# An encoder layer's history half: the last SSM state as a weighted sum of chunk inputs in place of scans, and small constants packed into three loads

### Which function is being tuned?

```python
def s5_mixer(u, h0_re, h0_im, lam_re, lam_im, log_step, b_re, b_im, c_re, c_im, d_skip, w_glu, b_glu):
    # u (B, L, 512): 32 groups of 16 channels, each drives one complex state of 64 dimensions
    dt = jnp.exp(log_step)[:, None]
    mag = jnp.exp(lam_re * dt)
    ab_re, ab_im = mag * jnp.cos(lam_im * dt), mag * jnp.sin(lam_im * dt)      # a = exp(lambda dt)
    ...
    _, _, hr, hi = lax.associative_scan(combine, (a_re, a_im, bu_re, bu_im), axis=1)   # h[t] = a h[t-1] + Bb u[t]
    y = einsum(hr, c_re) - einsum(hi, c_im) + d_skip * u
    y = gelu(y); y = y * sigmoid(y @ w_glu + b_glu)
    return y, hr[:, -1], hi[:, -1]

def trunk_layer(x, attn, ...):
    q, k, v, u = split(x @ w_in)
    h = layer_norm(DN_ALPHA * x + concat(attn(q, k, v), s5_mixer(u, ...)) @ w_out)
    f = (silu(g) * up) @ w_down                     # g, up = split(h @ w_gate_up)
    return layer_norm(DN_ALPHA * h + f)
```

### What does the change do?

The last state of each history strip is no longer scanned: it is a sum over the strip's 64 chunks of the chunk inputs S[n], each weighted by a to the power 8(63 - n), taken from a table T3 (magnitude times cosine and sine, made by GpSimd). The four strips' sums are folded with a to the power 512 (p512). The history is cut into eight steps, each of one channel tile and two of its four row groups, over all four strips at once: TensorE does 32 matmuls of 256 columns, VectorE four products and one reduction. All steps stand behind strip 3. The first two are between strip 4's transposes, four between its first projections, and the last two behind the convolution tables. The table Wst is filled between the projections of strip 2. Xb, which Wst is made of, is expanded by GpSimd instead of VectorE, and a second operation (times 1.0) is added to that form and to Bm's. xb of strip 2 is made by ScalarE instead of GpSimd. The bias and gain rows are scaled on ScalarE after strip 3 instead of after strip 0, w_out is loaded behind the history's end, and the loads are in another order. Three packed arrays (`ssm16`, `consts`, `bc`) take the place of fifteen small ones. Not shown below are the declarations, the host's packing, and waits on `s_mm` and `s_fr` that count from strip 4 now.

```diff
+CONSTS = (("gcol", 6 * KT), ("flag", 1), ("hbias", 1), ("dcol", 4), ("bglu", 4), ("sink", 8), ("emask", 4))
+NCONST = sum(n for _, n in CONSTS)
+CONST_AT = {name: sum(n for _, n in CONSTS[:i]) for i, (name, _) in enumerate(CONSTS)}
...
-TP_SEQ += [("cache",)] + [("wst", g) for g in range(8)]
-TP_SEQ += [("x", _s, g) for _s in range(2, 6) for g in range(4)]
+TP_SEQ += [("cache",)] + [("x", 2, g) for g in range(4)] + [("wst", g) for g in range(8)]
+TP_SEQ += [("x", _s, g) for _s in range(3, 6) for g in range(4)]
...
+            T3 = tb("T3", [128, 16, 3, NC], F32)
+            Rh = tb("Rh", [128, 2, 16 * NPREV], F32)
+            p512 = tb("p512", [128, 2, 16], F32)
...
-                for dst, src in ((lamr, "lamr"), (lami, "lami"), (dtt, "lstep"), (kvec, "kvec")):
-                    sp.dma_start(out=dst[:], in_=dr[src]).then_inc(p_ssm, 16)
+                sp.dma_start(out=ssm16[:], in_=dr["ssm16"]).then_inc(p_ssm, 16)
                 for t in range(4):
                     load_x(t)
-                for dst, src in ((Bqr, "bqr"), (Bqi, "bqi"), (Cqr, "cqr"), (Cqi, "cqi")):
-                    sp.dma_start(out=dst[:], in_=dr[src]).then_inc(p_bc, 16)
-                sp.dma_start(out=emask[:], in_=dr["emask"]).then_inc(p_em, 16)
-                for dst, src in ((gcol, "gcol"), (flag, "flag"), (hbias, "hbias"), (dcol, "dcol"), (bglu, "bglu")):
-                    sp.dma_start(out=dst[:], in_=dr[src]).then_inc(p_cn, 16)
-                sp.dma_start(out=sinkexp[:], in_=dr["sink"]).then_inc(p_sk, 16)
-                for t in range(4, 8):
+                sp.dma_start(out=consts[:], in_=dr["consts"]).then_inc(p_cn, 16)
+                sp.dma_start(out=bc[:], in_=dr["bc"]).then_inc(p_bc, 16)
+                for t in range(4, 16):
                     load_x(t)
                 sp.dma_start(out=b0f, in_=dr["gbc"][1, 0:64, :]).then_inc(p_g, 16)
                 sp.dma_start(out=G0a[:], in_=dr["gbc"][0]).then_inc(p_g, 16)
                 sp.dma_start(out=Hs[:, 0], in_=dr["st_re"]).then_inc(c_st, 16)
                 sp.dma_start(out=Hs[:, 1], in_=dr["st_im"]).then_inc(c_st, 16)
+                for t in range(16, 20):
+                    load_x(t)
                 for sq in range(4):
                     sp.dma_start(out=dr["kwin_s"][sq, 0:64, :], in_=dr["ck"][sq, 64:128, :]).then_inc(w_o, 16)
                     sp.dma_start(out=dr["vwin_s"][sq, 0:64, :], in_=dr["cv"][sq, 64:128, :]).then_inc(w_o, 16)
-                for t in range(8, 24):
+                for t in range(20, 24):
                     load_x(t)
                 for s in range(NPREV, NSTRIP):
...
-                def states_pair(k, parts=(0, 1)):
-                    P, half = k // 2, k % 2
-                    if parts[0] == 0:
-                        if k == 0:
-                            pe.wait_ge(tp_ev, TP_AT[("wst", 7)] + 1)
+                def history(h):
+                    ct, pair = h // 2, h % 2
+                    if h == 0:
+                        pe.wait_ge(tp_ev, TP_AT[("wst", 7)] + 1)
                         for n in range(4):
-                            wait_acc_free(pe, ("proj", 2 * P + 1, n))
-                        if k > 0:
-                            pe.wait_ge(s_fr, k)
-                    for i in parts:
-                        ct = 2 * half + i
-                        uc = chunks(uprev[:, ct, P * 1024:(P + 1) * 1024])
-                        for comp in range(2):
-                            col = (i * 2 + comp) * 2 * NC
-                            for r in range(T):
-                                for jj in range(4):
-                                    ins = pe.matmul(BIG[:, jj, col:col + 2 * NC],
-                                                    lhsT=Wst[jj * 32:(jj + 1) * 32, ct, T - 1 - r, comp, :],
-                                                    rhs=uc[jj * 32:(jj + 1) * 32, :, r], start=r == 0, stop=r == T - 1,
-                                                    tile_position=(jj * 32, 0), skip_group_check=True)
-                        if i == 1:
-                            ins.then_inc(s_mm, 1)
+                            wait_acc_free(pe, ("proj", NPREV - 1, n))
+                    if h >= 2:
+                        pe.wait_ge(hh_fr, h - 1)
+                    uc = chunks(uprev[:, ct, :])
+                    for comp in range(2):
+                        col = comp * NPREV * NC
+                        for r in range(T):
+                            for jj in (2 * pair, 2 * pair + 1):
+                                ins = pe.matmul(BIG[:, jj, col:col + NPREV * NC],
+                                                lhsT=Wst[jj * 32:(jj + 1) * 32, ct, T - 1 - r, comp, :],
+                                                rhs=uc[jj * 32:(jj + 1) * 32, :, r], start=r == 0, stop=r == T - 1,
+                                                tile_position=(jj * 32, 0), skip_group_check=True)
+                    ins.then_inc(hh_mm, 1)
...
-                def pair_turning(k, nxt):
-                    transposes("x", nxt, (0, 1))
-                    states_pair(k, (0,))
-                    transposes("x", nxt, (2,))
-                    states_pair(k, (1,))
-                    transposes("x", nxt, (3,))
                 def states_turning(s, nxt):
                     transposes("x", nxt, (0, 1))
                     transposes("x", s)
                     proj(s, range(4))
                 cache_tr()
-                state_tables()
-                pair_turning(0, 2)
-                proj(2, range(4))
-                pair_turning(1, 3)
+                transposes("x", 2)
+                for n in range(4):
+                    proj(2, (n,))
+                    state_tables((2 * n, 2 * n + 1))
+                transposes("x", 3)
                 proj(3, range(6))
-                pair_turning(2, 4)
-                proj(4, range(4))
+                transposes("x", 4, (0, 1))
+                history(0)
+                transposes("x", 4, (2,))
+                history(1)
+                transposes("x", 4, (3,))
+                for n in range(4):
+                    proj(4, (n,))
+                    history(2 + n)
                 conv_tables()
-                states_pair(3)
-                proj(4, range(4, 10))
+                history(6)
+                proj(4, (4, 5))
+                history(7)
+                proj(4, range(6, 10))
                 states_turning(4, 5)
...
+                act.wait_ge(d_mag, 2)
+                act.activation(out=magS[:], in_=magS[:], func=AF.Exp).then_inc(a_mag, 1)
...
-                    if s == 0:
-                        act.wait_ge(p_g, 32)
-                        act.mul(out=b0f, in_=b0f, mul=ALPHA).then_inc(a_b0, 1)
-                        act.mul(out=G0a[:], in_=G0a[:], mul=ALPHA).then_inc(a_b0, 1)
+                        if s == 2:
+                            ev_state_tables((2 * n, 2 * n + 1))
                     if s == 1:
-                        ev_state_tables()
+                        ev_cache()
+                        ln0(2)
+                act.wait_ge(p_g, 32)
+                act.mul(out=b0f, in_=b0f, mul=ALPHA).then_inc(a_b0, 1)
+                act.mul(out=G0a[:], in_=G0a[:], mul=ALPHA).then_inc(a_b0, 1)
                 ev_tT("x", 4)
...
+                    dv.tensor_tensor(out=magS[:], in0=lam[:].unsqueeze(2).broadcast_to([128, 16, NC + 1]),
+                                     in1=kvec[:, SLOT0:].unsqueeze(1).broadcast_to([128, 16, NC + 1]),
+                                     op=ALU.mult).then_inc(d_mag, 1)
...
+                    dv.tensor_tensor(out=p512[:, 0], in0=magS[:, :, NC], in1=cosT[:, :, NC], op=ALU.mult)
+                    dv.tensor_tensor(out=p512[:, 1], in0=magS[:, :, NC], in1=sinT[:, :, NC], op=ALU.mult).then_inc(d_tab, 1)
...
-                def states_prev(k):
-                    P, half = k // 2, k % 2
-                    js = slice(8 * half, 8 * half + 8)
-                    S = BIG[:].rearrange("p a (c b q n) -> p c b a q n", c=2, b=2, q=2)
-                    own.settle()
+                def history(h):
+                    ct, pair = h // 2, h % 2
+                    own.settle()
+                    dv.wait_ge(hh_mm, h + 1)
                     for comp in range(2):
-                        if P > 0:
-                            own.did(dv.tensor_copy(out=pair_slots(M, comp, 0)[:, :, 0], in_=Hc[:, comp, js]))
-                    dv.wait_ge(s_mm, k + 1)
-                    for buf, tab in ((M, cosT), (G, sinT)):
+                        prod = M[:, comp, 0:1024].rearrange("p (a q b n) -> p a q b n", a=2, q=NPREV, b=2)
+                        for b_ in range(2):
+                            S = BIG[:, 2 * pair:2 * pair + 2, b_ * NPREV * NC:(b_ + 1) * NPREV * NC]
+                            tab = T3[:, 4 * ct + 2 * pair:4 * ct + 2 * pair + 2, 1 - comp + b_, :]
+                            ins = dv.tensor_tensor(out=prod[:, :, :, b_, :], in0=S.rearrange("p a (q n) -> p a q n", n=NC),
```

(194 more changed lines are left out.)

58 lines of the change are left out of this document (22 added, 36 removed).

### What did one profiled run look like?

The page is one execution under the profiler, slowest core; times in us unless marked ns, Lnnn a source line. Parts: engine busy times, 40 slices in busy tenths (PEclk is TensorE's granted clock), DMA queues, the critical chain, the costliest instruction groups (busy, mean ns, idle before and its releaser), DMA issues. The chain is left out here.

```text
span 1067.8 us, 21629 instructions; the slowest of 8 cores (1059.0 to 1067.8 us)
## 1 busy us (share of the span) xinstructions
PE 930.3 (87%) x8196; PEld 518.2 (49%) x8196; DVE 537.4 (50%) x984; ACT 376.5 (35%) x565; POOL 286.7 (27%) x255
## 2 busy tenths in 40 slices
PE   0588788788888988686859999999999999999996
PEld 0244445435435536444435565445555445655542
DVE  6989885655755855646122232542223363223264
ACT  4656435454464474364132231211122112113120
POOL 3265230250322230411100023431004142012242
PEclk9987687998998998896789999999999999999998
DMA  9945434831803503218559995218855424855021
GB/s 205 238 127 79 100 41 97 143 60 63 196 2 120 145 1 124 86 36 219 107 124 229 240 219 97 79 57 177 181 99 84 83 72 120 171 102 102 15 66 79
DMA packets 47348, 122.39 MB, mean 115 GB/s; under 512 B 8400, under 2 KB 20432, under 8 KB 47248
## 3 DMA queue, kind: packets, MB, share of 16 engines
q0 software_dynamic: 16592, 45.91, 27.8%
q1 hardware_dynamic: 30656, 75.10, 22.5%
HBM read 142.84 MB, written 30.10 MB: 162 GB/s over the span
## 5 line engine op out<-in xcount | busy, mean ns | idle before, releaser
L1855 PE MATMUL BIG<-d_hT,d_wgu 128*128 128x256 bf16 (+1 forms) x1376 | 232.7, 328 | 6.2 <-DVE d_actT L1958 6.2
L1855 PEld LDWEIGHTS BIG<-d_hT,d_wgu 128*128 128x128 bf16 x1376 | 135.4, 98 | 96.5 <-issue 7.1
L1867 PE MATMUL d_down<-d_wdn,d_actT 128*128 128x512 bf16 x792 | 171.4, 379 | 0.0
L1958 DVE TENSOR_TENSOR d_actT<-BIG,d_sgq 128x512 bf16<-128x512 f32 (+1 forms) x88 | 49.0, 558 | 167.8 <-PE BIG L1855 156.2
L1867 PEld LDWEIGHTS d_down<-d_wdn,d_actT 128*128 128x128 bf16 x792 | 77.5, 98 | 92.8
L1855 PE MATMUL ACC<-d_hT,d_wgu 128*128 128x256 bf16 (+1 forms) x688 | 118.0, 325 | 0.5 <-DVE d_actT L1958 0.5
L1886 ACT ACTIVATE d_sgq<-BIG 128x512 bf16<-128x512 f32 (+1 forms) x88 | 43.0, 490 | 169.3 <-PE BIG L1855 160.6
L1983 POOL DMA_DIRECT2D d_wgu<-w_gate_up x62 | 33.0, 533 | 255.0 <-PE BIG L1855 172.3
L541 PE MATMUL ACC<-tT,w_inb 128*128 128x512 bf16 (+1 forms) x288 | 75.8, 423 | 21.0 <-ACT tT L913 7.3
L1855 PEld LDWEIGHTS ACC<-d_hT,d_wgu 128*128 128x128 bf16 x688 | 67.2, 98 | 44.8 <-issue 1.0
L523 PE MATMUL TP<-identb,xb 128*128 128x128 bf16 x416 | 37.7, 248 | 45.5 <-ACT xb L884 29.9
(11 more groups left out here) (204 smaller groups left out, 1345.3 us busy)
## 6 DMA issues: line engine op xcount, KB each, us to landing
d_wgu<-w_gate_up POOLq DMA_DIRECT2D x66, 512.0 KB, 9.0
z_sc<-xr SPq DMA_DIRECT2D x18, 512.0 KB, 4.8
d_r1q<-z_sc SPq DMA_DIRECT2D x18, 512.0 KB, 16.4
xt<-xprev SPq DMA_DIRECT2D x16, 512.0 KB, 17.1
xt<-xmain SPq DMA_DIRECT2D x16, 512.0 KB, 6.6
xr<-xmain SPq DMA_DIRECT2D x16, 512.0 KB, 12.2
y_main<-d_yo SPq DMA_DIRECT2D x16, 512.0 KB, 2.6
wdn_bf<-w_down POOLq DMA_DIRECT2D x11, 512.0 KB, 11.6
```

What stands on the lines that cost most here:

```text
L1855: ins = pe.matmul(gu_bank(u, g)[:, 0:cn], lhsT=wgu[b][:, kt, g * 128:(g + 1) * 128], rhs=hT[p % 2][:, kt, c0:c0 + cn], start=kt == 0, stop ...
L1867: ins = pe.matmul(dnb[h][:], lhsT=actT[:, j, n * 128:(n + 1) * 128], rhs=wdn[:, j, h * 512:(h + 1) * 512], start=j == 0, stop=j == NJ - 1)
L1958: dv.tensor_tensor(out=actT[:, j, c0:c0 + cn], in0=gu_bank(u, 1)[:, 0:cn], in1=sgq[u % 2][:, 0:cn], op=ALU.mult).then_inc(am, 1)
```

### What were the times without the change?

| | |
|---|---|
| median of 3 runs | 1069.02 us (1067.68 to 1069.04) |
| profiled execution, slowest core's span | 1067.8 us |
| TensorE busy | 930.3 us (87%) |
| VectorE, ScalarE, GpSimd busy | 537.4, 376.5, 286.7 us |
| history scans on VectorE (L1355), 16 of 520 elements | 19.0 us |
| 0 to 100 us, VectorE busy in each 20 us | 10.9, 17.3, 19.5, 17.4, 19.2 us |
| 100 to 180 us, VectorE busy in each 20 us | 18.3, 17.3, 16.6, 10.2 us |
| 0 to 100 us, TensorE busy in each 20 us | 0.0, 9.4, 14.3, 16.0, 18.7 us |
| 100 to 180 us, TensorE busy in each 20 us | 15.5, 15.9, 18.1, 19.1 us |
| granted TensorE clock in each 20 us from 40 to 180 us | 0.83, 0.80, 0.76, 0.76, 0.66, 0.74, 0.74 |

### Did it help?

Change in run time: +7.5%.

The changed kernel took 1152.26 us against 1068.35 us: a ratio of 1.0753, 95% interval 1.0720 to 1.0785, so 80 us slower. The direction was forecast, the size was not: 1097 us was predicted, with 1112 us as the upper bound. The profiled execution spans 1148.2 us on its slowest core, 80.4 us more than before; strip 5's turning (the transposes of its xb on TensorE), the last point the prediction timed, starts 71.5 us later than in the earlier trace rows.

A forecast was written before the change was run, and what follows sets the result against it. TensorE's order of work was taken to set the time up to strip 5's turning and to bound the kernel behind it: 1069 + 32 (later start of strip 5's turning) - 4 (higher clock) = 1097 us, range 1078 to 1112.

The forecast's parts named there:

- strip 5's turning: TensorE's transposes of strip 5's xb: claimed to start near 195 us instead of 162.5, TensorE idle some 16 us.
- VectorE's saving: VectorE loses 16 scans (19.0 us) and half of the rotations, claimed to be work in TensorE's shadow.
- the two waits: TensorE waiting for xb: 17 us of GpSimd and ScalarE work before strip 4, some 16 us idle before strip 5.
- TensorE's own history work: 512 matmuls of 128 columns become 256 of 256; claimed to stay at 7.4 us for a quarter.
- strip 4's turning: TensorE's transposes of strip 4's xb: claimed to start near 117 us instead of 115.1.
- its first four projection groups: Strip 4's projections on TensorE behind its turning: claimed 24.5 us together with four eighths of the history.
- strip 3's projection: On TensorE, without its half of the history: claimed to end near 99 us instead of 113.
- the small waits that were to go: On TensorE's path: ScalarE's gain-load wait after strip 0 (3.3 us), gaps between state tables, some load queueing, claimed removed.
- VectorE's and GpSimd's work from the last history matmul to strip 5's xb: Claimed 5.3 us last step, about 5 us fold, then 14.5 us for strip 5's statistics, roots, clears and xb.
- perhaps 4 us of a higher clock: Behind strip 5's turning, order unchanged and TensorE-bound: claimed little comes back, perhaps 4 us.

### Why was the prediction too low?

The kernel got 80 us slower, where 28 were forecast. Two causes make up most of it: two new waits of TensorE for xb (the kernel took 37 us less without them) and history matmuls on two of four row groups (29 us less with four). It was said that VectorE's saving would be worth nothing, that the two waits would cost some 32 us, and that TensorE's own history work would take as long as before. The first two held; the third is the step that failed: it took 59.1 us, not 30.4.

**Main cause of the miss: two row groups of TensorE idle during the history.** The history's matmuls use 32 of the 128 rows each, one of four row groups. The kernel before swept over all four row groups, 512 matmuls of 128 columns in 30.4 us. The changed one has 256 of 256 columns, as many columns in all, but only two row groups between two pieces of full-array work, and took 59.1 us. The prediction multiplied matmuls by columns and kept 7.4 us for a quarter of the history; it was 14.8. With the sweeps of the changed kernel put back over all four groups, still at 256 columns, the history took 29.6 us and the kernel 1121.3 us, 29 us less than the 1150.0 us of the changed one. A slot (one matmul in each of the groups that work, side by side) lasts 237 ns at 128 columns (30.4 us over 128 slots) and 462 ns at 256, 1.8 ns per column whether two groups or four work in it.

The Trainium skill, TensorEngine Tiling (Array Packing), Key Properties, says that different tiles of the array can load weights and multiply in parallel. The trace agrees: twice the groups, the same 7.4 us. The Trainium skill, TensorE: Matmul & The Clock Gate, Part 3, gives 3.07 times for four row groups of matmuls of 512 columns; from two groups to four, 2.0 times was measured here.

**Why a column costs 1.8 ns.** The chunk inputs read every eighth bf16 value, 16 bytes apart. With neighbouring columns instead, the same 32 matmuls took 3.60 us at a granted clock of 0.50 and 1.92 at 1.00, where the stepped read took 7.39 us at clocks from 0.50 to 0.88. The slow read is the same in the kernel before, so it did not cause the loss, but it is what the idle groups were multiplied with. The Trainium skill, SBUF — State Buffer, Door 1: The DMA port swizzle, names 16-byte lines and a penalty for each access that enters a new one; the factor of 2 to 4 between the two reads is in line with that.

**The larger cause, forecast: the two waits for xb.** GpSimd makes strip 4's xb behind the bias rows, and those wait for a row that ScalarE now scales after strip 3: 17 us forecast, 17.02 measured. Strip 5's layer norm stands behind the whole history on VectorE: 16 us forecast, 15.22 measured. With strip 4's roots and xb put ahead of the bias rows, and strip 5's layer norm ahead of the last two history steps, the kernel took 1112.7 us, 37 us less than the changed one. That is 5 more than the two waits; a load of w_out moved too, and where the 5 us come from was not isolated.

**The sum at strip 5's turning** (the transposes of its xb), forecast at 195 us and measured at 234, against 162.5 before. History work on TensorE +28.7 us (59.1 less 30.4), the wait ahead of strip 4 +14.7 (17.0 less 2.3), the wait ahead of strip 5 +15.2: 58.6 of 71.5. Strip 4's projections add 7.4: their 72 matmuls of 512 columns took 27.7 us instead of 20.3, with granted clocks of 0.50 to 0.61 in four of their stretches among the two-group sweeps. The last 5.5 us are what remains, and waits before strip 4 are of that size: 5.5 us for strip 2's xb on ScalarE, which were none before, and 6.5 us for w_in against 2.6, with others that went. Against the forecast the 39 us are mostly 29.5 of history work (59.1 less 29.6), 4 of strip 4's turning, which started at 121.2 and not near 117, and 4 of its first four projection groups, 13.9 us and not 9.7. The 4 us at strip 4 come from before it: strip 3's projection ended at 104.2 us, not near 99, since the small waits that were to go were replaced by others. Nor were they small: TensorE waited 28 us between its first matmul and strip 5's turning in the kernel before, though never for a scan. VectorE's and GpSimd's work from the last history matmul to strip 5's xb took 24.7 us, as forecast (24.8).

The kernel lost another 8.9 us behind that point (80.4 less 71.5); "perhaps 4 us of a higher clock" went the other way. With the 39 us ahead of it, that is 52 of the 53 us by which the forecast fell short. TensorE's waits for nothing but its own instructions ahead of the SSM output grew from 7.6 to 14.3 us over the span; that this is the place of those 8.9 us is a reading, not shown. Over the eight cores the stretch took 903.8 to 914.2 us, against 898.5 to 905.4 before, so some of it is the slowest core's own; by the medians of the cores it is 6 us.

**The term that was right but worthless.** VectorE's 16 scans (19.0 us) went, but 8 reductions came in their place (18.3 us). The 32 products stayed (19.8 us before, 19.9 after), so what VectorE saved is the additions between products and scans (11.8 us) and the small steps around the scans. In the changed kernel VectorE waited 57.8 us for TensorE ahead of those products: its relief lay in TensorE's shadow, as forecast. This is read from the trace; no run put the scans back.

**Both causes mended at once** gave 1093.2 us, still 1.0151 times the kernel before (1.0024 to 1.0277). So the two causes together are 57 of 82 us by the medians, 59 of 80 by the fastest run of each kernel, and less than the 66 us that they gave one by one. The rest, the early waits and the projections at a lower clock among them, was not taken apart. Nothing measured shows a gain from the weighted sum or from the packed loads.

### What carries over to other kernels?

Where matmuls use a part of the array's rows, do not multiply matmuls by columns: the cost is that of the busiest row group, and in these runs groups helped each other only where their matmuls stood near each other, with no full-array work between. Ask of each engine that loses work whether anybody waited for it, and of each step that moves behind another what the next stage's first input stands behind: both 15 to 17 us waits could be read off the program's order to within a microsecond.

### What did the hardware show that was not expected?

- Matmuls of different row groups overlap even when they aren't neighbours in the program. With eight of one group, then eight of the other, 32 took 9.18 us, where 7.39 is full overlap of two groups and 14.8 none. The same order by pairs in the kernel before gave 4.70 us for 64, where 3.80 is full overlap. A lag of four matmuls per group fits both numbers, and in the first run the starts in the trace show it: four alone, twelve pairs, four alone. How the lag depends on anything else was not tried.
- A read in steps of 16 bytes hid the clock altogether: a sweep of 16 slots of 256 columns took 7.39 us at a granted clock of 0.50 and at 0.90.
- VectorE and GpSimd held each other up in large operations. Of the small table Bm's four instructions of 256 columns on GpSimd, the first ran ahead of VectorE's products of 128x2304 and took 0.49 us; the other three ran beside them and took 5.24, 2.77 and 5.16 us. Each of the three ended 0.3 us after one of these products (0.7 to 0.8 us in the kernel before). Xb's sixteen of 512 columns, beside VectorE's layer norms, took 0.68 us each. The other way round, VectorE's small nmr instruction, 0.16 us in most places, took 2.25 us beside GpSimd's 2.38 us product for the table T3, and the two ended within 0.02 us of each other. What the two engines share is not shown. So Bm's totals, 14.01 us before and 13.58 after, say nothing of what the second operation (times 1.0) did. Shortest, median and longest of the four, in ns:

```profile
L1642 POOL TENSOR_SCALAR a_Bm<-a_q,consts_t x4: 487/3964/5241, 69.6 to 78.1; 128x256 bf16<-128x256 f32 x4
```
